# Differential attention output norm: heads kept with tokens on partitions, first pair normalised earlier

## The chip, the cores and the metric

The kernel runs on one core of one Trainium2 chip. The metric is device time in microseconds (us) of one execution of the whole program; lower is better. The program is written in Bass: every engine has its own instruction list, and the engines wait for each other on semaphores.

## The reference, cut to what matters

Two layers, 128 context tokens and 512 latent tokens (640 in all, five tiles of 128). In each layer three token mixers run; only the first, differential attention (branch A), is touched here:

```python
def diff_block(q, k, v, lam):                       # 4 heads, 2 maps each, head width 64, value width 128
    s = jnp.einsum('bqmhd,bsmhd->bmhqs', q, k).astype(jnp.float32) * scale
    p = jax.nn.softmax(s, axis=-1)
    w = (p[:, 0] - lam * p[:, 1]).astype(v.dtype)
    return jnp.einsum('bhqs,bshe->bqhe', w, v)
...
oa = over_query_blocks(lambda qb: diff_block(qb, ak, av, lam), aq)
oa = (rms_norm(oa, p['diff_out_norm']) * (1.0 - lam_init)).reshape(b, t, A_WIDTH)
...
merged = (g[:, :, 0] * (oa @ p['w_branch_a']) + ...)
```

So every head's output (128 values a token) is divided by its root mean square over those 128 values, multiplied by a gain per value channel, and then goes as an operand into the product with `w_branch_a`.

## The kernel before, in words

One plan, a list of steps, is walked by every engine; each engine emits its own instructions for the steps that it takes part in. Within an engine the order is that of the plan. Nothing else sorts the work.

**Attention A.** `attention("A", ...)` goes through 18 score steps, numbered i = 0 to 17, and then two more passes (18, 19) that drain the pipeline. Step i takes one head and one tile of 128 query tokens (the context tile is done for two heads at once: i = 4 for heads 0 and 1, i = 13 for heads 2 and 3). Heads 0 and 1 have their last values step at i = 10. In a pass the plan has, in this order: hooks (if any), `score` of i (TensorE; VectorE takes the row maxima `negmax`), `expo` of i (ScalarE, writes `prob`), `turnp` of i-1 (TensorE turns `prob` into `probT`; ScalarE and VectorE copy), `values` of i-2 (TensorE), `soft` of i (VectorE scales and combines the two maps in `prob`), and pieces of gate products as filler (`gate_quarter`, line L1406 on TensorE), two of the passes in three. TensorE's `score` of i+1 waits for both exponentials of i (`exp_done`), since it overwrites their PSUM banks.

**The norm of a head's output, before.** `values` puts the value channels on partitions and the tokens along the free axis (`oT`). A mean over partitions needs TensorE. For a pair of heads p the steps are:
- `osq`: ScalarE squares the two heads (L1882, into `merged`).
- `ostat`: TensorE multiplies the squares with a column of ones, ten products of one column (L1609); VectorE makes mean plus eps (L2218, L2222); GpSimd takes the power -0.5 (L2375); VectorE puts the ten results on ten diagonal matrices (L2227).
- `obcast`: TensorE multiplies ones with the diagonals, four products of 320 columns (L1619), to spread them over partitions; VectorE scales `oT` in place (L2235).

The hooks put `osq` of pair 0 ahead of pass 16, `ostat` ahead of pass 18 and `obcast` ahead of pass 19. Pair 1 follows the attention: `osq`, `ada`, `ostat`, a gate product (L1384), `obcast`, `ada`, `osplit` (splits `oT` in high and low part for branch A's product), a second gate product, and then branch A's product. `ada` is a small product with conditioning weights (L1259 and L1269) whose result VectorE copies out of PSUM bank 6 (L2020); the gate products write bank 6 too and wait for that copy.

**Weights.** A unit of 1 MB goes by DMA into one of two `raw` slots, in an order written in the plan. ScalarE makes its high part `whi` (L1709) and VectorE its low part `wlo` (L2064), both in halves; the slot's next DMA is issued when `wlo` of the last half is done.

Of the kernel before, what the change touches and what calls it, by code (L numbers as in the profile page):

```python
# [34 lines left out]
ALU = mybir.AluOpType  # L35
# [4 lines left out]
P = 128  # L40
# [9 lines left out]
NT = T // P  # L50
# [41 lines left out]
def build_plan():  # L92
# [9 lines left out]
    def add(kind, **k):  # L102
        plan.append(dict(step=kind, l=at["l"], **k))
# [358 lines left out]
    def mixers(more):  # L462
# [9 lines left out]
        else:  # L472
# [240 lines left out]
def signals(s):  # L713
# [98 lines left out]
    if k == "ostat":  # L812
        return dict(ostat_done=1, oeps_ready=1, omean_ready=1, ors_ready=1, odiag_ready=2)
    if k == "obcast":
        return dict(obc_done=2, o_normed=2)
    if k == "osplit":
# [100 lines left out]
def program(nc, x_ctx, x_lat, c_lat, cache_dk, cache_dv, cache_ckv, cache_kpe, cache_gk, cache_gv, c_ctx,  # L917
# [5 lines left out]
    with ctx:  # L923
# [83 lines left out]

        osquare = merged[:, 0:NH, :]
        odiag = merged[:, NH:2 * NH, :].rearrange("p h (t c) -> p h t c", c=P)

# [195 lines left out]
        def _(pe):  # L1206
# [13 lines left out]
            if True:  # L1220
# [353 lines left out]
                def values(s):  # L1574
# [12 lines left out]
                    turned = probT[:, s["n"] % 2, :, :]  # L1587
                    ms = range(1 if br == "A" else 2)
                    w = P if br == "A" else 64
                    if q == 0:  # L1590
                        for i in range(2):
# [9 lines left out]

                def ostat(s):
                    pe.wait_ge(S["osq_ready"], n("osq_ready"))
# [9 lines left out]
                def obcast(s):  # L1613

                    for j in range(2):
                        h = 2 * s["p"] + j
                        pe.wait_ge(S["odiag_ready"], n("odiag_ready", j - 1))
                        for out, c in halves(j):
                            mm = pe.matmul(out, ones[:, :], merged[:, NH + h, c:c + HALF], start=True, stop=True)  # L1619
                        mm.then_inc(S["obc_done"], 1)  # L1620

                do = dict(params=params, tail=tail, tail_turn=tail_turn, ada=ada, ada_turn=ada_turn, stat=stat, spread=spread, tm=tm, up_both=up_both, gate_part=gate_part, gate_quarter=gate_quarter, gate=gate, branch=branch, wo=wo, up=up, down=down,
                          turnc=turnc, turn=turn, upmm=upmm, score=score, turnp=turnp, values=values, ostat=ostat,
                          obcast=obcast)
                walk(pe, PLAN, do, lambda s: do[s["step"]](s), n)
# [14 lines left out]
        def _(act):  # L1640
# [13 lines left out]
            if True:  # L1654
# [224 lines left out]
                def osq(s):  # L1879
                    act.wait_ge(S["av_read"], n("av_read"))  # L1880
                    for h in (2 * s["p"], 2 * s["p"] + 1):
                        act.activation(osquare[:, h, :], oT[:, h, :], ACT.Square).then_inc(S["osq_ready"], 1)  # L1882

# [22 lines left out]
                def up_out2(s):  # L1906
# [6 lines left out]
                do = dict(params=params, tail=tail, gains=gains_, warm=warm, norm=norm, wo_out=wo_out, down_out=down_out, apply=apply, split=split, acc=acc, tick=tick, turn=turn, turnc=turnc, gate=gate, gate_quarter=gate_quarter, expo=expo,  # L1913
                          turnp=turnp, osq=osq, osplit=osplit, msplit=msplit, up_out=up_out,
                          up_out2=up_out2, cache=cache)
# [8 lines left out]
        def _(dve):  # L1924
# [9 lines left out]
            if True:  # L1934
# [270 lines left out]
                def values(s):  # L2205
                    if not s["last"]:
                        return
                    p = s["p"]
                    dve.wait_ge(S["av_done"], n("av_done", 1))
                    if s["q"] == 0:  # L2210
                        dve.tensor_copy(oT[:, p:p + 2, 0:P], bank(7, 2 * P).rearrange("p (i c) -> p i c", c=P))\
                           .then_inc(S["av_read"], 1)
                    else:
                        dve.tensor_copy(oT[:, p, P:T], bank(7)).then_inc(S["av_read"], 1)

                def ostat(s):
                    d = oden[:, 0, 2 * s["p"]:2 * s["p"] + 2, :]
                    dve.scalar_tensor_tensor(out=orstd[:, :].rearrange("p (j t) -> p j t", j=2), in0=d, scalar=EPS, in1=d, op0=ALU.mult, op1=ALU.mult)\  # L2218
                       .then_inc(S["oeps_ready"], 1)
                    dve.wait_ge(S["oeps_ready"], n("oeps_ready", 1))  # L2220
                    dve.wait_ge(S["ostat_done"], n("ostat_done", 1))
                    dve.scalar_tensor_tensor(out=omean[:, :], in0=bank(0, 2 * NT), scalar=1.0 / VD,  # L2222
                                             in1=orstd[:, :], op0=ALU.mult, op1=ALU.add)\
# [7 lines left out]
                def obcast(s):  # L2231
                    for j in range(2):
                        h = 2 * s["p"] + j
                        dve.wait_ge(S["obc_done"], n("obc_done", j + 1))
                        dve.scalar_tensor_tensor(out=oT[:, h, :], in0=oT[:, h, :], scalar=dgain[:, 0:1], in1=run(j),  # L2235
                                                 op0=ALU.mult, op1=ALU.mult).then_inc(S["o_normed"], 1)

# [62 lines left out]
                def up_out(s):  # L2300
                    u = n.turn * 2 + s["a"] + s["f0"]
                    for j, v in enumerate((va, vg)):
# [11 lines left out]
                        for a, b in ((0, SEQ), (SEQ, T)):  # L2314
# [5 lines left out]
                do = dict(gains=gains_, ada_row=ada_row, tail_mod=tail_mod, next_mod=next_mod, mod=modulation, mod_pair=mod_pair, keep=keep, norm=norm, apply=apply, split=split, tick=tick, flush=flush, score=score,  # L2320
                          soft=soft, turnp=turnp, values=values, ostat=ostat, obcast=obcast, osplit=osplit, merge=merge,
                          msplit=msplit, zero=zero, wo_out=wo_out, wo_out2=wo_out2, down_out=down_out,
# [120 lines left out]
```

## Time and profile before

| | us |
|---|---|
| median of 3 runs | 2561.24 |
| the 3 runs | 2559.7, 2561.24, 2568.17 |
| span of the profiled execution | 2558.3 |

The span is from the first to the last instruction of one execution that the hardware profiler took; that execution's own time is not among the three. Engines: PE is TensorE (PEld its weight loads), DVE is VectorE, ACT is ScalarE, POOL is GpSimd, SPq is the queue from which SyncE issues DMAs. In a row of the timeline stand: start (us), duration, engine, line, operation, output<-inputs, shapes, how many instructions in it; in square brackets the engine's idle time before it and what ended it. An fp32 product counts as two instructions, a transpose as one.

### The profile page before, as it was taken

The numbers are of one execution on the slowest core, as the hardware profiler recorded it, in microseconds if no ns is written. First come the engines' busy times: TensorE is split into PE (matmuls) and PEld (weight loads), VectorE is DVE, ScalarE is ACT, GpSimd is POOL, SyncE is SP. The second block draws the span as 40 slices with busy tenths as digits, with TensorE's granted clock in tenths as the row PEclk, the third lists the DMA queues.
The fourth block names the chain that finished last, engine by engine and source line by source line (L and its number), as shares of the span: only waits on it lengthen the run. The fifth ranks groups of instructions, "written<-read, shape, count | busy, mean of one in ns | idle before, by whom it ended". The sixth has DMA issues, their size and how long they took to land.

```text
span 2558.3 us, 42837 instructions
## 1 busy us (share of the span) xinstructions
PE 2477.1 (97%) x17115; PEld 2255.8 (88%) x17115; DVE 1356.2 (53%) x2405; ACT 972.9 (38%) x1713; POOL 406.4 (16%) x362
## 2 busy tenths in 40 slices
PE   7999999999999999999999999999999999999998
PEld 5878977798799999999977789778978999999998
DVE  4675366736755454245447743775476554533442
ACT  5453255424534432133244523553344243322332
POOL 0500022033020221022004001221310202210220
PEclk8999999999999999999999999999999999999999
DMA  7312232422132222322332012321310412222222
GB/s 241 98 34 67 60 108 82 133 88 60 31 119 67 66 71 73 87 66 70 101 102 74 18 67 73 94 99 59 95 34 24 143 50 80 64 74 79 82 58 82
DMA packets 252833, 202.80 MB, mean 79 GB/s; under 512 B 9876, under 2 KB 235910, under 8 KB 252678
## 3 DMA queue, kind: packets, MB, share of 16 engines
q1 hardware_dynamic: 245574, 197.67, 25.5%
q10 hardware_dynamic: 7104, 2.95, 0.4%
q8 instruction: 111, 1.82, 0.3%
q14 instruction: 44, 0.36, 0.0%
HBM read 196.50 MB, written 4.10 MB: 78 GB/s over the span
## 4 chain that ended last, share of the span: by engine, by line
PE 88%; DVE 4%; ACT 3%; issue 1%; DMA 1%; SPq 1%; POOL 1%; ACTq 0%; POOLq 0%; DVEq 0%
PE ps L1384 48%; PE ps L1406 8%; PE ps L1557 6%; PE ps L1571 4%; PE ps L1598 4%; PE ps L1369 3%; PE ps L1371 3%; PE ps L1370 3%; PE ps L1453 1%; PE ps L1496 1%; ACT prob L1842 1%; PE ps L1259 1%; PE ps L1513 1%; PE ps L1516 1%; DVE wlo L2064 1%
## 5 line engine op out<-in xcount | busy, mean ns | idle before, releaser
L2064 DVE TENSOR_TENSOR wlo<-raw,whi 128x1024 fp32r<-128x1024 f32 (+4 forms) x284 | 357.3, 1258 | 435.9 <-ACT whi L1709 434.4
L1384 PE MATMUL ps<-hhi,whi 128*128 128x320 f32 x1856 | 425.1, 310 | 7.5 <-DVE wlo L2064 3.8
L1384 PE MATMUL ps<-hlo,whi 128*128 128x320 f32 x1856 | 423.6, 309 | 0.0
L1384 PE MATMUL ps<-hhi,wlo 128*128 128x320 f32 x1856 | 423.1, 309 | 0.0
L1709 ACT ACTIVATE whi<-raw 128x1024 fp32r<-128x1024 f32 (+4 forms) x284 | 277.7, 978 | 378.8 <-PE ps L1384 294.9
L1384 PEld LDWEIGHTS ps<-hhi,whi 128*128 128x128 f32 x1856 | 309.9, 188 | 9.8 <-DVE wlo L2064 5.1
L1384 PEld LDWEIGHTS ps<-hlo,whi 128*128 128x128 f32 x1856 | 311.0, 188 | 0.0
L1384 PEld LDWEIGHTS ps<-hhi,wlo 128*128 128x128 f32 x1856 | 311.0, 188 | 0.0
L2364 POOL TENSOR_TENSOR rstd<-smean,mhalf 128x4 f32<-128x4 f32 (+3 forms) x96 | 114.5, 1195 | 549.1 <-DVE smean L2125 548.3
L2149 DVE TENSOR_REDUCE negmax<-ps 128x1 f32<-128x640 f32 x192 | 150.9, 819 | 63.4 <-PE ps L1557 62.3
L1406 PE MATMUL ps<-hhi,whi 128*128 128x320 f32 x512 | 176.8, 345 | 1.5 <-issue 1.5
L1842 ACT ACTIVATE prob<-ps,negmax 128x640 f32<-128x640 f32 x192 | 150.5, 791 | 68.2 <-DVE negmax L2149 68.2
L2388 POOL TENSOR_TENSOR va<-va,vg 128x640 f32<-128x640 f32 x44 | 74.8, 1699 | 638.7 <-ACT vg L1908 638.7
L1384 PE MATMUL ps<-ahi,whi 128*128 128x320 f32 x704 | 160.9, 309 | 4.5 <-DVE wlo L2064 3.9
L1384 PE MATMUL ps<-ahi,wlo 128*128 128x320 f32 x704 | 160.5, 308 | 0.0
L1384 PE MATMUL ps<-alo,whi 128*128 128x320 f32 x704 | 160.3, 309 | 0.0
L1406 PE MATMUL ps<-hhi,wlo 128*128 128x320 f32 x512 | 158.5, 310 | 0.0
L1406 PE MATMUL ps<-hlo,whi 128*128 128x320 f32 x512 | 158.3, 309 | 0.0
L1852 ACT ACTIVATE probT<-ps 128x512 f32<-128x512 f32 (+1 forms) x172 | 88.2, 513 | 170.3 <-PE ps L1571 170.3
L1369 PE MATMUL ps<-whi,hhi 128*128 128x512 f32 (+2 forms) x400 | 146.3, 366 | 1.1 <-ACT vC L1746 0.9
L1371 PE MATMUL ps<-whi,hlo 128*128 128x512 f32 (+2 forms) x400 | 144.4, 361 | 0.0
L1370 PE MATMUL ps<-wlo,hhi 128*128 128x512 f32 (+2 forms) x400 | 144.0, 360 | 0.0
(249 smaller groups left out, 4321.9 us busy)
## 6 DMA issues: line engine op xcount, KB each, us to landing
raw<-in_w_up SPq DMA_DIRECT2D x88, 512.0 KB, 5.0
raw<-in_w_in SPq DMA_DIRECT2D x40, 1024.0 KB, 5.3
raw<-in_w_ada SPq DMA_DIRECT2D x29, 1024.0 KB, 5.3
raw<-in_w_down SPq DMA_DIRECT2D x16, 768.0 KB, 4.7
raw<-in_w_down SPq DMA_DIRECT2D x16, 640.0 KB, 4.5
adaw<-in_w_ada SPq DMA_DIRECT2D x8, 1024.0 KB, 11.2
raw<-in_w_o SPq DMA_DIRECT2D x8, 1024.0 KB, 5.7
raw<-in_w_branch_a SPq DMA_DIRECT2D x4, 1024.0 KB, 5.0
```

Source lines behind the costliest of these rows:

```text
L1369: pe.matmul(out, hhi[:, kt, c], wh, start=kt == 0, stop=False)
L1370: pe.matmul(out, hhi[:, kt, c], wl, start=False, stop=False)
L1371: mm = pe.matmul(out, hlo[:, kt, c], wh, start=False, stop=kt == KD - 1)
L1384: mm = pe.matmul(out, w[:, sub, c], m[:, kt, o:o + HALF], start=first and i == 0 and a == 0, stop=last and i == len(ks) - 1 and a == 2)
L1406: mm = pe.matmul(bank(6)[:, OFF:], w[:, s["sub"], c], m[:, kt, o:o + HALF], start=kt == a == 0, stop=kt == KD - 1 and a == 2)
L1557: mm = pe.matmul(out, qt[:, q * P:(q + 1) * P], kt[:, SEQ + c:SEQ + c + HALF], start=True, stop=True)
L1571: mm = pe.transpose(bank(bk)[:, i * P:(i + 1) * P], src, ident[:, :])
L1709: act.activation(dst(whi), src, ACT.Copy).then_inc(S["hi_ready"], 1)
L1842: act.activation(prob[:, slot + m, :], run(m), ACT.Exp, bias=negmax[:, at], accum_out=sums)\
L2064: dve.tensor_tensor(dst(wlo), src, dst(whi).bitcast(F32), ALU.subtract).then_inc(S["lo_ready"], 1)
L2149: dve.tensor_reduce(negmax[:, slot + m:slot + m + 1], run(m), AX.X, ALU.max, negate=True)\
L2364: pool.tensor_tensor(rstd[:, par, 0:heads], smean[:, par, 0:heads], mhalf[:, 0:heads], ALU.pow)\
```

## The change

- `values` of branch A swaps its operands: the turned probabilities are the stationary operand and the values the moving one, so that tokens come out on partitions. The result is kept in `oS`, which lies in the first half of `merged`; the squares lie in its second half. `oT` is written only when the head is turned.
- The sum of squares is a `tensor_reduce` on VectorE along the free axis, two a pair; TensorE has no part in `ostat` any more.
- The scaling by the inverse root is a `tensor_tensor` on VectorE, in place in `oS`, two a pair.
- A new step `oturn` replaces `obcast`: ten transposes of 128x128 on TensorE, then ScalarE copies PSUM to `oT` and applies the gain, two activations a pair.
- The hooks of pair 0 move: `osq` ahead of pass 12 (was 16), `ostat` ahead of pass 14 (was 18), `oturn` ahead of pass 18 (`obcast` was ahead of 19).

```diff
-                  {-2: [dict(kind="osq", p=0)], 0: [dict(kind="ostat", p=0)], 1: [dict(kind="obcast", p=0)]})
+                  {-6: [dict(kind="osq", p=0)], -4: [dict(kind="ostat", p=0)], 0: [dict(kind="oturn", p=0)]})
         add("osq", p=1)
         ada()
         add("ostat", p=1)
         gate()
-        add("obcast", p=1)
+        add("oturn", p=1)
         ada()
...
# TensorE
+                def oturn(s):
                     pe.wait_ge(S["exp_done"], n("exp_done"))
                     pe.wait_ge(S["csub_ready"], n("csub_ready"))
                     pe.wait_ge(S["o_normed"], n("o_normed"))
-                    for i in range(2 * NT):
-                        t = i % NT
-                        mm = pe.matmul(bank(0)[:, i:i + 1], osquare[:, 2 * s["p"] + i // NT, t * P:(t + 1) * P], ones[:, 0:1],
-                                       start=True, stop=True)
-                    mm.then_inc(S["ostat_done"], 1)
...
+                        pe.wait_ge(S["o_scaled"], n("o_scaled", j - 1))
+                        for t in range(NT):
+                            mm = pe.transpose(line(j, P, off=t * P), by_tile(oS, h)[:, t, :], ident[:, :])
+                        mm.then_inc(S["oturn_done"], 1)
# ScalarE
+                def oturn(s):
+                    for j in range(2):
+                        act.wait_ge(S["oturn_done"], n("oturn_done", j + 1))
+                        act.activation(oT[:, 2 * s["p"] + j, :], line(j), ACT.Identity, scale=dgain[:, 0:1]).then_inc(S["o_normed"], 1)
# VectorE, ostat
+                    for j in range(2):
+                        dve.wait_ge(S["osq_ready"], n("osq_ready", j - 1))
+                        dve.tensor_reduce(omean[:, j * NT:(j + 1) * NT], by_tile(osquare, 2 * s["p"] + j), AX.X, ALU.add)\
+                           .then_inc(S["osum_ready"], 1)
                     dve.wait_ge(S["oeps_ready"], n("oeps_ready", 1))
-                    dve.wait_ge(S["ostat_done"], n("ostat_done", 1))
...
                     dve.wait_ge(S["ors_ready"], n("ors_ready", 1))
                     for j in range(2):
-                        dve.tensor_tensor(odiag[:, 2 * s["p"] + j, :, :], ident[:, :].unsqueeze(1).to_broadcast([P, NT, P]),
-                                          orstd[:, j * NT:(j + 1) * NT].unsqueeze(2).to_broadcast([P, NT, P]), ALU.mult)\
-                           .then_inc(S["odiag_ready"], 1)
+                        x = by_tile(oS, 2 * s["p"] + j)
+                        dve.tensor_tensor(x, x, orstd[:, j * NT:(j + 1) * NT].unsqueeze(2).to_broadcast([P, NT, P]), ALU.mult)\
+                           .then_inc(S["o_scaled"], 1)
```

VectorE in attention A between passes 13 and 14. Before, `soft` of 13 is followed at once by the maxima of 14 (in the changed kernel the same lines stand six further down):

```order
L2167 TENSOR_TENSOR prob<-prob,crden 128x256
L2170 TENSOR_TENSOR prob<-prob 128x256
L2149 TENSOR_REDUCE negmax<-ps 128x1 x2
L2214 COPY oT<-ps 128x512
L2182 RECIPROCAL rden<-oden 128x1
```

And of the change, at the same place:

```order
L2173 TENSOR_TENSOR prob<-prob,crden 128x256
L2176 TENSOR_TENSOR prob<-prob 128x256
L2224 SCALAR_TENSOR_TENSOR orstd<-oden 128x10
L2228 TENSOR_REDUCE omean<-merged 128x5 x2
L2232 SCALAR_TENSOR_TENSOR omean<-omean,orstd 128x10
L2238 TENSOR_TENSOR merged<-merged,orstd 128x640 x2
L2155 TENSOR_REDUCE negmax<-ps 128x1 x2
L2220 COPY merged<-ps 128x512
L2188 RECIPROCAL rden<-oden 128x1
```

Six instructions of pair 0's `ostat` now stand between `soft` of 13 and the maxima of 14, with GpSimd's power between the fourth and the fifth.

TensorE behind the gate piece of pass 17 (L1406, in the changed kernel L1409). Before:

```order
L1406 MATMUL ps<-hhi,wlo 128x320
L1609 MATMUL ps<-ones,merged 128x1 x10
L1571 MATMUL ps<-ident,prob 128x128 x5
L1598 MATMUL ps<-probT,vA 128x128 x5
L1406 MATMUL ps<-hhi,whi 128x320
```

And of the change:

```order
L1409 MATMUL ps<-hhi,wlo 128x320
L1621 MATMUL ps<-ident,merged 128x128 x10
L1574 MATMUL ps<-ident,prob 128x128 x5
L1598 MATMUL ps<-vA,probT 128x128 x5
L1409 MATMUL ps<-hhi,whi 128x320
```

In the place of pair 0's ten one-column products stand its ten transposes, ahead of the last turn of the probabilities.

TensorE one gate piece later, up to the first gate product behind the attention. Before:

```order
L1406 MATMUL ps<-hlo,whi 128x320
L1406 MATMUL ps<-hhi,wlo 128x320
L1619 MATMUL ps<-merged,ones 128x320 x4
L1598 MATMUL ps<-probT,vA 128x128 x5
L1259 MATMUL ps<-raw,cpad 32x256 x8
L1609 MATMUL ps<-ones,merged 128x1 x10
L1384 MATMUL ps<-hhi,whi 128x320 x2
```

And of the change:

```order
L1409 MATMUL ps<-hlo,whi 128x320
L1409 MATMUL ps<-hhi,wlo 128x320
L1598 MATMUL ps<-vA,probT 128x128 x5
L1262 MATMUL ps<-raw,cpad 32x256 x8
L1387 MATMUL ps<-hhi,whi 128x320 x2
```

Pair 0's four products with diagonals are gone, and so are pair 1's one-column products; pair 1's ten transposes stand behind the gate product, where its four products with diagonals stood.

## Rows read from the trace of the kernel before

**Rows 1.** The page: busy time, share of the span, instructions.
```profile
PE 2477.1 (97%) x17115; PEld 2255.8 (88%) x17115; DVE 1356.2 (53%) x2405; ACT 972.9 (38%) x1713; POOL 406.4 (16%) x362
```

**Rows 2.** Timeline of layer 1, VectorE: end of pass 13, maxima of 14.
```profile
1457.10 0.69 DVE L2159 TENSOR_REDUCE oden<-prob 128x4 f32<-128x512 f32 x1 [0.51 <-ACT prob L1836]
...
1458.74 0.42 DVE L2170 TENSOR_TENSOR prob<-prob 128x256 f32<-128x256 f32 x1
1459.81 1.55 DVE L2149 TENSOR_REDUCE negmax<-ps 128x1 f32<-128x640 f32 x2 [0.65 <-PE ps L1557]
```

**Rows 3.** Timeline of layer 1, ScalarE and TensorE: passes 14 and 15.
```profile
1459.99 1.28 PE L1598 MATMUL ps<-probT,vA 128*128 128x128 f32 x10
1462.39 1.35 PE L1557 MATMUL ps<-kA,qA 64*128 64x320 f32 x8 [1.12 <-ACT prob L1842]
...
1460.67 0.79 ACT L1842 ACTIVATE prob<-ps,negmax 128x640 f32<-128x640 f32 x1 [1.69 <-DVE negmax L2149]
```

**Rows 4.** Timeline of layer 1, ScalarE ahead of pass 12.
```profile
1449.47 0.44 ACT L1827 ACTIVATE gated<-ps 128x320 f32<-128x320 f32 x1 [0.39 <-PE ps L1406]
1451.61 0.79 ACT L1842 ACTIVATE prob<-ps,negmax 128x640 f32<-128x640 f32 x1 [1.69 <-DVE negmax L2149]
```

**Rows 5.** Timeline of layer 1: squares, statistics and diagonals of pair 1.
```profile
1486.13 1.36 ACT L1882 ACTIVATE merged<-oT 128x640 f32<-128x640 f32 x2 [3.57 <-DVE oT L2214]
...
1490.05 0.17 DVE L2222 SCALAR_TENSOR_TENSOR omean<-ps,orstd 128x10 f32<-128x10 f32 x1 [3.12 <-PE ps L1609]
1492.29 1.56 DVE L2227 TENSOR_TENSOR merged<-ident,orstd 128x640 f32<-128x640 f32 x2 [2.07 <-POOL orstd L2375]
1493.77 1.22 DVE L2064 TENSOR_TENSOR wlo<-raw,whi 128x1024 fp32r<-128x1024 f32 x1
```

**Rows 6.** Timeline of layer 1, TensorE after the last score.
```profile
1476.31 2.29 PE L1609 MATMUL ps<-ones,merged 128*128 128x1 f32 x20
1478.46 0.74 PE L1571 MATMUL ps<-ident,prob 128*128 128x128 f32 x5
...
1481.93 2.33 PE L1619 MATMUL ps<-merged,ones 128*128 128x320 f32 x8
...
1484.09 1.28 PE L1598 MATMUL ps<-probT,vA 128*128 128x128 f32 x10
...
1485.30 1.07 PE L1259 MATMUL ps<-raw,cpad 128*32 128x256 f32 x16
...
1502.73 0.54 PE L1384 MATMUL ps<-hhi,whi 128*128 128x320 f32 x2 [1.96 <-DVE wlo L2064]
```

**Rows 7.** Timeline of layer 1: the weight unit ahead of the second gate product.
```profile
1495.01 0.37 SPq L1172 DMA_DIRECT2D raw<-in_w_branch_a  x1
...
1499.98 1.06 ACT L1709 ACTIVATE whi<-raw 128x1024 fp32r<-128x1024 f32 x1 [2.15 <-DMA raw<-in_w_branch_a]
...
1501.07 1.23 DVE L2064 TENSOR_TENSOR wlo<-raw,whi 128x1024 fp32r<-128x1024 f32 x1 [0.92 <-ACT whi L1709]
1502.21 0.42 DVE L2020 COPY ada_rows<-ps 128x256 f32<-128x256 f32 x1
```

**Rows 8.** Timeline of layer 0, TensorE at the same places.
```profile
211.97 2.29 PE L1609 MATMUL ps<-ones,merged 128*128 128x1 f32 x20
...
219.17 2.31 PE L1619 MATMUL ps<-merged,ones 128*128 128x320 f32 x8
...
240.51 0.53 PE L1384 MATMUL ps<-hhi,whi 128*128 128x320 f32 x2 [0.95 <-DVE wlo L2064]
```

**Rows 9.** Stretches: length, busy (count) of PE, PEld, DVE, ACT, POOL, granted clock, DMA.
```profile
205.00:210.00 5.00, 5.00 (x39) 4.18 (x38) 4.01 (x8) 3.07 (x7) 0.00 (x0) 1.00 0.00 0
...
216.00:218.00 2.00, 2.00 (x10) 2.00 (x9) 1.39 (x2) 0.00 (x0) 0.58 (x1) 0.50 0.00 0
...
820.00:822.00 2.00, 0.61 (x5) 0.56 (x5) 1.37 (x3) 1.97 (x4) 0.00 (x0) 1.00 0.00 0
822.00:824.00 2.00, 2.00 (x11) 2.00 (x10) 1.70 (x3) 1.97 (x4) 0.00 (x0) 0.60 0.03 8
```

More of the change, by code:

```diff
@@ L812, in signals @@
     if k == "ostat":
-        return dict(ostat_done=1, oeps_ready=1, omean_ready=1, ors_ready=1, odiag_ready=2)
-    if k == "obcast":
-        return dict(obc_done=2, o_normed=2)
+        return dict(osum_ready=2, oeps_ready=1, omean_ready=1, ors_ready=1, o_scaled=2)
+    if k == "oturn":
+        return dict(oturn_done=2, o_normed=2)
     if k == "osplit":
@@ L1006, in program, with by_tile @@
         ps = ctx.enter_context(nc.psum_tensor("ps", [P, 8 * 512], F32))
-        osquare = merged[:, 0:NH, :]
-        odiag = merged[:, NH:2 * NH, :].rearrange("p h (t c) -> p h t c", c=P)
+        oS = merged[:, 0:NH, :]
+        osquare = merged[:, NH:2 * NH, :]
+        def by_tile(x, h):
+            return x[:, h, :].rearrange("p (t c) -> p t c", c=P)
         squared = adaT[:, 0, 0:D]
@@ L1587, in values @@
                     turned = probT[:, s["n"] % 2, :, :]
-                    ms = range(1 if br == "A" else 2)
-                    w = P if br == "A" else 64
-                    if q == 0:
+                    ms, w = range(2), 64
+                    if br == "A":
+                        for i in range(2 if q == 0 else 1):
+                            out = bank(7)[:, i * P:(i + 1) * P] if q == 0 else bank(7)[:, (q - 1) * P:q * P]
+                            ks = (0,) if q == 0 else range(1, NT + 1)
+                            for k in ks:
+                                mm = pe.matmul(out, turned[:, i if q == 0 else k - 1, :], v(p + i, 0, k),
+                                               start=k == ks[0], stop=k == ks[-1])
+                    elif q == 0:
                         for i in range(2):
@@ L1606, in ostat @@
                     pe.wait_ge(S["o_normed"], n("o_normed"))
-                    for i in range(2 * NT):
-                        t = i % NT
-                        mm = pe.matmul(bank(0)[:, i:i + 1], osquare[:, 2 * s["p"] + i // NT, t * P:(t + 1) * P], ones[:, 0:1],
-                                       start=True, stop=True)
-                    mm.then_inc(S["ostat_done"], 1)
-                def obcast(s):
                     for j in range(2):
                         h = 2 * s["p"] + j
[L1617 to L1620, printed above, removed]
+                        pe.wait_ge(S["o_scaled"], n("o_scaled", j - 1))
+                        for t in range(NT):
+                            mm = pe.transpose(line(j, P, off=t * P), by_tile(oS, h)[:, t, :], ident[:, :])
+                        mm.then_inc(S["oturn_done"], 1)
                 do = dict(params=params, tail=tail, tail_turn=tail_turn, ada=ada, ada_turn=ada_turn, stat=stat, spread=spread, tm=tm, up_both=up_both, gate_part=gate_part, gate_quarter=gate_quarter, gate=gate, branch=branch, wo=wo, up=up, down=down,
-                          turnc=turnc, turn=turn, upmm=upmm, score=score, turnp=turnp, values=values, ostat=ostat,
-                          obcast=obcast)
+                          turnc=turnc, turn=turn, upmm=upmm, score=score, turnp=turnp, values=values, oturn=oturn)
                 walk(pe, PLAN, do, lambda s: do[s["step"]](s), n)
@@ L1881, in osq @@
                     for h in (2 * s["p"], 2 * s["p"] + 1):
-                        act.activation(osquare[:, h, :], oT[:, h, :], ACT.Square).then_inc(S["osq_ready"], 1)
+                        act.activation(osquare[:, h, :], oS[:, h, :], ACT.Square).then_inc(S["osq_ready"], 1)
+                def oturn(s):
+                    for j in range(2):
+                        act.wait_ge(S["oturn_done"], n("oturn_done", j + 1))
+                        act.activation(oT[:, 2 * s["p"] + j, :], line(j), ACT.Identity, scale=dgain[:, 0:1]).then_inc(S["o_normed"], 1)
                 def osplit(s):
@@ L1913, in _ @@
                 do = dict(params=params, tail=tail, gains=gains_, warm=warm, norm=norm, wo_out=wo_out, down_out=down_out, apply=apply, split=split, acc=acc, tick=tick, turn=turn, turnc=turnc, gate=gate, gate_quarter=gate_quarter, expo=expo,
-                          turnp=turnp, osq=osq, osplit=osplit, msplit=msplit, up_out=up_out,
+                          turnp=turnp, osq=osq, oturn=oturn, osplit=osplit, msplit=msplit, up_out=up_out,
                           up_out2=up_out2, cache=cache)
@@ L2207, in values @@
                         return
-                    p = s["p"]
+                    p, to = s["p"], oS if s["br"] == "A" else oT
                     dve.wait_ge(S["av_done"], n("av_done", 1))
                     if s["q"] == 0:
-                        dve.tensor_copy(oT[:, p:p + 2, 0:P], bank(7, 2 * P).rearrange("p (i c) -> p i c", c=P))\
+                        dve.tensor_copy(to[:, p:p + 2, 0:P], bank(7, 2 * P).rearrange("p (i c) -> p i c", c=P))\
                            .then_inc(S["av_read"], 1)
                     else:
-                        dve.tensor_copy(oT[:, p, P:T], bank(7)).then_inc(S["av_read"], 1)
+                        dve.tensor_copy(to[:, p, P:T], bank(7)).then_inc(S["av_read"], 1)
                 def ostat(s):
@@ L2320, in _ @@
                 do = dict(gains=gains_, ada_row=ada_row, tail_mod=tail_mod, next_mod=next_mod, mod=modulation, mod_pair=mod_pair, keep=keep, norm=norm, apply=apply, split=split, tick=tick, flush=flush, score=score,
-                          soft=soft, turnp=turnp, values=values, ostat=ostat, obcast=obcast, osplit=osplit, merge=merge,
+                          soft=soft, turnp=turnp, values=values, ostat=ostat, osplit=osplit, merge=merge,
                           msplit=msplit, zero=zero, wo_out=wo_out, wo_out2=wo_out2, down_out=down_out,
```

11 lines of the change are left out of this document (2 added, 9 removed).

## The prediction

> **What bounds the kernel now.** I read the page first: TensorE is busy for 97% of the span [rows 1]. A microsecond counts only if it comes off TensorE's own list or off a wait that TensorE has. The change touches some 60 us in each of the two layers: attention A from pass 12 on and the stretch up to the second gate product. So I read the timeline of that place engine by engine, layer 1 first.
>
> In the passes of the attention there is a ring over three engines. VectorE takes the maxima of a pass, ScalarE, which sat idle for 1.69 us until the first maximum came [rows 3], makes the exponentials, and TensorE's next score waits for both of them. At pass 15 TensorE had nothing to fill in and waited 1.12 us for the exponentials of 14 [rows 3]. VectorE is the head of the ring: after `soft` of 13 it ended at 1459.16 (1458.74 + 0.42), and the maxima of 14 began at 1459.81, 0.65 us later, when the scores were there [rows 2]. So at pass 14 VectorE has 0.65 us to spare, and whatever more is put there moves the maxima, the exponentials, the scores of 15 and all that follows.
>
> After the last score TensorE has no gap up to the first `ada` at 1485.30. There the norm of pair 0 is paid in TensorE's own time: the one-column products from 1476.31 to 1478.46, the diagonals from 1481.93 to 1484.09 [rows 6]. Then a chain sets the end of the stretch: squares of pair 1, statistics, diagonals, the `wlo` that stands behind them in VectorE's list (1493.77, [rows 5]), the DMA that this `wlo` releases (1495.01), its `whi` (1499.98), its `wlo` (1501.07), the copy of `ada`'s rows (1502.21 + 0.42 = 1502.63) [rows 7]; the second gate product starts 0.10 later, at 1502.73 [rows 6]. The row names `wlo` as what ended the wait; the copy came last, and the product needs the bank that it empties.
>
> **The change part by part.**
>
> *Swapped operands of `values`.* Still five products of 128 columns in ten instructions, and the same copies. The last copy of the turned probabilities is a pass old by then, so that it makes no difference which operand they are. Zero.
>
> *`osq` of pair 0, now ahead of pass 12.* 1.36 us on ScalarE [rows 5]. Its gate activation ends at 1449.91 and the exponential starts at 1451.61, so 1.70 are free [rows 4]: covered with 0.3 to spare. Without that cover it would cost at most the 1.36.
>
> *`ostat` of pair 0, now ahead of pass 14.* On VectorE, in order: the small eps instruction 0.2 (one of its kind took 0.17 [rows 5]); two reductions, each over 640 elements. The nearest rows are 0.69 for 512 elements from SBUF and 1.55 for two over 640 from PSUM [rows 2]; I take 1.5, bounds 1.4 and 1.8. From the mean through GpSimd's power to the scaling 2.24 (1490.05 to 1492.29), of which 2.07 is spent waiting for it; the scaling has the shape of the diagonals, 1.48 for two (1492.29 to 1493.77) [rows 5]. With 0.1 for the two handovers, 5.5 us that begin at 1459.2. The maxima of 14 then start at 1464.7 in place of 1459.8: **4.9 us later**. Queued behind are both exponentials of 14, and the scores of 15 behind those. No gate piece stands there, so TensorE has nothing to do meanwhile. Its gap grows from 1.12 to 6.0 us, and all of the 4.9 is lost, in both layers: +9.8 (bounds 9.4 to 10.4).
>
> *Clock.* In layer 0 the one-column products are followed by a stretch at a granted clock of 0.50, 1.2 GHz [rows 9]. From them to the diagonals it takes 7.20 us there and 5.62 in layer 1, where the same products left the clock alone [rows 6, 8]: a fall costs 1.58. Elsewhere 2 us in which TensorE was busy for only 0.61 came just ahead of a stretch at 0.60 [rows 9]. A gap of 6 us should do that too, in both layers. Part of the low stretch would lie in the gap itself, so I take 1.0 each, between 0 and 1.58: +2.0.
>
> The Trainium skill's page "TensorE: Matmul & The Clock Gate", section on the HAM clock gate, has the throttled state as the default, released by activity and coming back when the engine idles; by it both gaps would end at the low clock, as I assume. Its part on PE-mode transposes says that they do not count as busy in the same way, which speaks against the change, since it sets ten more beside five (a rival, below). No row isolates them; in the attention, where every pass has such a turn of five, the clock stays at 1.00 [rows 9].
>
> *Pair 0 after the last score.* Off TensorE's list: 2.15 (one-column products) and 2.16 (diagonals). On it: ten transposes. Five took 0.6 (1478.46 to 1479.04; the row's 0.74 contains overlap with the next [rows 6]); ten in a run I take at 1.2, between 1.1 and, at the price of `values` products, 2.4. Gain 3.1, bounds 1.9 and 3.2. ScalarE's two copies, some 1.4, stand ahead of its copy of the last turned probabilities, but their reader comes only behind a `values` step and a gate piece: hidden.
>
> *Pair 1.* Everything starts 3.1 earlier. From squares to mean before: 1486.13 to 1490.05, 3.92 [rows 5], through TensorE. Now the first square (0.7), the wait behind the copy of `ada`'s rows and eps (0.42 in [rows 7]; to 0.9 in all), two reductions 1.5, handover: 2.45. That saves 1.45. From the mean on, the chain is as before: 2.24, 1.48, `wlo`, DMA, `whi`, `wlo`, copy. So the second gate product starts 3.1 + 1.45 = **4.55 us earlier** in layer 1, relative to the last gate piece. TensorE's own list is shorter still (2.2 for the one-column products and 1.2 of idle time ahead of them), but that only makes its wait for the weights longer, from 2.0 to about 4.5. What is late next is again the DMA's unit, not TensorE.
>
> Layer 0 has the same chain, but from 211.97 to 240.51, 28.54 against 26.42 in layer 1 [rows 6, 8], because of the two falls of the clock behind one-column products. These products go, so layer 0 should come to the same length: 4.55 + 2.1 = 6.65. Both layers: -11.2 (bounds -8.8 and -11.6).
>
> **Sum**, on the profiled span of 2558.3: -11.2 + 9.8 + 2.0 = +0.6. The span lies 2.9 below the median of the runs, and the profiled execution's own time is not listed; I add the difference to the median: 2561.24 + 0.6, about 2561.8. The gain behind the attention is real and the stall in it eats it.
>
> **The rivals.**
>
> *The steps between the passes are free* (faster). That would be so if VectorE's work at pass 14 fell into its idle times. It idles in pieces, 0.51 and 0.65 us are those shown [rows 2], and the list is in order: the block, with GpSimd's 2 us in it, stands ahead of the maxima. If a later pass gave it back all the same, the time is 2561.2 - 11.2 = 2550. For it speaks only that VectorE is busy for 53%. Chance 0.09.
>
> *The clock stays low* (slower). If a gap of 6 us keeps TensorE at 1.2 GHz for some 10 us of work in each layer, half of it is lost: 5 each in place of 1. Then -11.2 + 9.8 + 10 = +8.6, 2570. It decides from a loss of 4.6 a layer on. Against it: where the clock fell in layer 0 it was back at the diagonals (7.20 less 5.62 is all that was lost). Chance 0.10.
>
> *The gain behind the attention stays away*, because something else in the chain of weights holds the second gate product: then only the 3.1 a layer of pair 0 and layer 0's clock count, -8.3 + 9.8 + 2 = +3.5, 2564.7. Chance 0.13.
>
> *The transposes pull the clock down* (no change, but near the edge). If ten and five transposes in a run did what the one-column products did, at four places (two a layer) and at 1.58 each, 6.3 more: -11.2 + 9.8 + 2.0 + 6.3 = +6.9, 2568. It is what the skill's sentence on transposes would lead to. Chance 0.06.
>
> *The forecast*: 0.62. With all its bounds it reaches from -2.2 (-11.6 + 9.4) to +4.8 (-8.8 + 10.4 + 3.2), 2559 to 2566; the three runs alone are 8.5 us apart, so 2556 to 2568 for its own range.
>
> **How the numbers follow.** A measurement of this kernel can tell about 0.3%, 7.7 us, from no change: faster is below 2553.5, slower above 2569. The forecast, the third and the fourth rival lie within, 0.81 together, of which I give 0.02 to either side for the scatter of the runs: same 0.77. Faster 0.11, slower 0.12. The range of 8 in 10 takes in part of both outer cases: 2553 to 2569.
>
> **What the changed kernel's profile would show.** VectorE's maxima of pass 14 about 5.5 us behind the end of `soft` 13, with an idle time of 2.07 for GpSimd in between; TensorE idle for some 6 us ahead of the scores of pass 15, in both layers; a granted clock below 1 in or just behind that gap, and none behind the place where the one-column products were; from the last gate piece of pass 17 to the second gate product 21.9 us in both layers; a wait of 4 to 5 us ahead of that product, whose source is the DMA of `w_branch_a`. I am wrong if the gap at pass 15 is under 3 us, if the reductions take much more than 0.8 each, or if the low clock lasts.

## The result

The changed kernel is slower, by a small amount that is clear of the scatter. Its median is 2569.24 us (20 runs, 2563.76 to 2571.58) against 2565.36 us (20 runs, 2558.56 to 2569.17) for the kernel before; the ratio is 1.0017, 95% interval 1.0010 to 1.0024, so some 4.4 us (the medians differ by 3.9). The forecast was 2561.8 with a range of 2553 to 2569; the measured median lies just above it. The profiled spans are 2563.6 and 2558.3 us; of the changed kernel the profiled execution's own time is known, 2565.44.

The page of the changed kernel, busy time of the engines:

```profile
PE 2466.1 (96%) x17043; PEld 2247.5 (88%) x17043; DVE 1355.3 (53%) x2405; ACT 978.2 (38%) x1721; POOL 406.4 (16%) x362
```

TensorE has 11.0 us less to do than in [rows 1] and the program takes longer: what was taken off its list came back as waits, and as work at a lower clock.

The timeline of layer 1, VectorE and GpSimd, between passes 13 and 14, which answers to [rows 2]:

```profile
1461.75 0.42 DVE L2176 TENSOR_TENSOR prob<-prob 128x256 f32<-128x256 f32 x1
1462.09 0.16 DVE L2224 SCALAR_TENSOR_TENSOR orstd<-oden 128x10 f32<-128x10 f32 x1
1462.17 1.53 DVE L2228 TENSOR_REDUCE omean<-merged 128x5 f32<-128x640 f32 x2
1463.82 0.17 DVE L2232 SCALAR_TENSOR_TENSOR omean<-omean,orstd 128x10 f32<-128x10 f32 x1
1464.07 1.95 POOL L2378 TENSOR_TENSOR orstd<-omean,mhalf 128x10 f32<-128x10 f32 x1 [69.30 <-DVE omean L2232]
1466.06 1.56 DVE L2238 TENSOR_TENSOR merged<-merged,orstd 128x640 f32<-128x640 f32 x2 [2.07 <-POOL orstd L2378]
1467.54 1.55 DVE L2155 TENSOR_REDUCE negmax<-ps 128x1 f32<-128x640 f32 x2
```

The whole block of pair 0 stands ahead of the maxima of pass 14, which start 5.37 us behind the end of `soft` (1462.17 to 1467.54). TensorE at the same place and up to the second gate product, answering to [rows 3] and [rows 6]:

```profile
1463.00 1.28 PE L1598 MATMUL ps<-vA,probT 128*128 128x128 f32 x10
1470.10 2.51 PE L1560 MATMUL ps<-kA,qA 64*128 64x320 f32 x8 [5.82 <-ACT prob L1843]
...
1477.22 1.35 PE L1560 MATMUL ps<-kA,qA 64*128 64x320 f32 x8
...
1486.82 1.25 PE L1621 MATMUL ps<-ident,merged 128*128 128x128 f32 x10
...
1492.54 1.07 PE L1262 MATMUL ps<-raw,cpad 128*32 128x256 f32 x16
...
1494.20 0.53 PE L1387 MATMUL ps<-hhi,whi 128*128 128x320 f32 x2 [0.59 <-DVE ada_rows L2026]
...
1508.48 0.87 PE L1387 MATMUL ps<-hhi,whi 128*128 128x320 f32 x2 [4.37 <-DVE wlo L2070]
```

There are two gaps, 5.82 us ahead of the scores of pass 15 and 4.37 ahead of the second gate product. Behind the first, the same eight products take 2.51 us in place of 1.35; behind the second the first pair takes 0.87 in place of 0.54. The stretches of layer 1 (columns as in [rows 9]; a granted clock of 1.00 is 2.4 GHz, 0.50 is 1.2 GHz) say why:

```profile
1464.00:1470.00 6.00, 0.28 (x3) 0.09 (x1) 3.62 (x5) 1.61 (x5) 1.95 (x1) 0.96 0.00 0
1470.00:1472.00 2.00, 1.90 (x8) 1.19 (x8) 1.27 (x3) 0.32 (x2) 0.00 (x0) 0.50 0.00 0
...
1474.00:1476.00 2.00, 2.00 (x10) 2.00 (x9) 1.55 (x6) 2.00 (x6) 0.00 (x0) 0.50 0.00 0
1476.00:1478.00 2.00, 2.00 (x14) 1.66 (x14) 1.75 (x2) 0.59 (x1) 0.00 (x0) 0.90 0.00 0
1504.00:1508.00 4.00, 0.11 (x1) 0.02 (x1) 1.18 (x2) 2.27 (x4) 0.00 (x0) 0.89 1.06 362
1508.00:1510.00 2.00, 1.52 (x6) 1.55 (x7) 2.00 (x5) 1.29 (x3) 0.00 (x0) 0.50 0.08 26
...
1512.00:1514.00 2.00, 2.00 (x10) 2.00 (x9) 0.00 (x0) 0.00 (x0) 0.00 (x0) 0.52 0.00 0
1514.00:1516.00 2.00, 2.00 (x16) 2.00 (x14) 0.00 (x0) 0.00 (x0) 0.00 (x0) 1.00 0.00 0
```

Over these gaps the clock is still high on average (0.96, 0.89). It is at 0.50 when the work starts again, and stays there until about 1476 and 1514. In layer 1 most of the low stretch fell on work, against what I had assumed. In layer 0 it was otherwise at pass 15: the wait is as long, but the clock had fallen earlier in it and was back sooner, so that more than half of the low stretch lay in the gap.

```profile
203.51 2.50 PE L1560 MATMUL ps<-kA,qA 64*128 64x320 f32 x8 [5.82 <-ACT prob L1843]
```

```profile
200.00:203.00 3.00, 0.00 (x0) 0.00 (x0) 3.00 (x5) 1.20 (x3) 0.00 (x0) 0.50 0.00 0
203.00:205.00 2.00, 1.49 (x6) 1.10 (x8) 1.36 (x4) 0.73 (x3) 0.00 (x0) 0.50 0.00 0
205.00:207.00 2.00, 2.00 (x11) 1.14 (x10) 0.95 (x2) 0.09 (x1) 0.00 (x0) 0.59 0.00 0
207.00:209.00 2.00, 2.00 (x17) 1.96 (x15) 1.49 (x5) 2.00 (x6) 0.00 (x0) 1.00 0.00 0
```

The fall cost pass 15 of layer 0 1.37 us (5.65 in place of 4.28) and that of layer 1 2.84 (7.12). How long the low clock falls on work thus differs from place to place in one execution.

Where the second wait comes from: the chain of weights in layer 1, answering to [rows 5] and [rows 7].

```profile
1493.38 1.36 ACT L1883 ACTIVATE merged<-merged 128x640 f32<-128x640 f32 x2 [1.40 <-DVE merged L2220]
...
1495.80 0.17 DVE L2232 SCALAR_TENSOR_TENSOR omean<-omean,orstd 128x10 f32<-128x10 f32 x1
1498.04 1.56 DVE L2238 TENSOR_TENSOR merged<-merged,orstd 128x640 f32<-128x640 f32 x2 [2.07 <-POOL orstd L2378]
1499.52 1.22 DVE L2070 TENSOR_TENSOR wlo<-raw,whi 128x1024 fp32r<-128x1024 f32 x1
...
1500.76 0.37 SPq L1175 DMA_DIRECT2D raw<-in_w_branch_a  x1
...
1505.73 1.06 ACT L1710 ACTIVATE whi<-raw 128x1024 fp32r<-128x1024 f32 x1 [2.14 <-DMA raw<-in_w_branch_a]
...
1506.82 1.23 DVE L2070 TENSOR_TENSOR wlo<-raw,whi 128x1024 fp32r<-128x1024 f32 x1 [6.08 <-ACT whi L1710]
1507.96 0.42 DVE L2026 COPY ada_rows<-ps 128x256 f32<-128x256 f32 x1
```

The weight split stands behind the norm in VectorE's list, its DMA behind the split, and the copy that frees bank 6 behind the next split. TensorE's list got shorter, this chain did not get as much shorter. The second gate product does not read the unit that arrives at 1505.73: in the plan its own weights are those split at 1499.52. It waits for that unit only because the copy of `ada`'s rows stands behind its split. To put the copy ahead of that split was not tried.

Cut at the same events in both profiles (score starts of TensorE, start of the second gate product, start of ScalarE's read of it), in us, layer 0 / layer 1:

| part | before | after | difference, both layers | forecast |
|---|---|---|---|---|
| scores of 14 to scores of 15 | 3.95 / 3.96 | 8.65 / 8.65 | +9.4 | +9.8 |
| scores of 15 to scores of 16 | 4.28 / 4.28 | 5.65 / 7.12 | +4.2 | +2.0 |
| scores of 16 to second gate product | 38.19 / 36.06 | 31.20 / 31.26 | -11.8 | -11.2 |
| second gate product to its read | 7.31 / 7.31 | 8.83 / 9.77 | +4.0 | 0 |
| sum | | | +5.8 | +0.6 |

### The profile page after: what moved, and what is told of

The parts are those of the page before. It is cut to its first block, busy times and chain, and to the rows that moved or that the text cites. A ratio compares the mean times of both kernels' runs of the same rounds, so it can differ in the third digit from the quotient of the medians.

```text
span 2563.6 us, 42701 instructions
## 1 busy us (share of the span) xinstructions
PE 2466.1 (96%) x17043; PEld 2247.5 (88%) x17043; DVE 1355.3 (53%) x2405; ACT 978.2 (38%) x1721; POOL 406.4 (16%) x362
## 4 chain that ended last, share of the span: by engine, by line
PE 88%; DVE 5%; ACT 3%; DMA 1%; issue 1%; POOL 1%; SPq 1%; POOLq 0%; DVEq 0%; ACTq 0%
PE ps L1387 48%; PE ps L1409 8%; PE ps L1560 6%; PE ps L1574 4%; PE ps L1372 3%; PE ps L1374 3%; PE ps L1373 3%; PE ps L1608 3%; PE ps L1499 1%; PE ps L1456 1%; PE ps L1598 1%; PE ps L1262 1%; ACT prob L1843 1%; PE ps L1516 1%; PE ps L1519 1%
## 5 line engine op out<-in xcount | busy, mean ns | idle before, releaser
L1409 PE MATMUL ps<-hhi,whi 128*128 128x320 f32 x512 | 176.9, 345 | 1.5 <-issue 1.5
L1409 PE MATMUL ps<-hhi,wlo 128*128 128x320 f32 x512 | 158.5, 310 | 0.0
L1409 PE MATMUL ps<-hlo,whi 128*128 128x320 f32 x512 | 158.3, 309 | 0.0
```

What stands on the lines that cost most here:

```text
L1409: mm = pe.matmul(bank(6)[:, OFF:], w[:, s["sub"], c], m[:, kt, o:o + HALF], start=kt == a == 0, stop=kt == KD - 1 and a == 2)
```

## The experiments

My theory, G: the cost of the move is the gap at pass 15 and the clock that falls behind it; and there is a second fall, behind the longer wait ahead of the second gate product. Rivals: M, the new arithmetic or the swapped operands cost the time wherever they stand; S, the stall costs but not the clock. Each ratio below is to the kernel before, timed together with the run, and has its 95% interval behind it. "Stage" is the time from the scores of pass 13 to the read of the second gate product, both layers together, in the profiled execution: 113.8 us before, 119.6 in the changed kernel.

**1. Pair 0's steps at their old places, new arithmetic kept.**

```diff
-                  {-6: [dict(kind="osq", p=0)], -4: [dict(kind="ostat", p=0)], 0: [dict(kind="oturn", p=0)]})
+                  {-2: [dict(kind="osq", p=0)], 0: [dict(kind="ostat", p=0)], 1: [dict(kind="oturn", p=0)]})
```

> The changed kernel with the hooks of pair 0 where they were before: squares ahead of pass 16, statistics and scaling ahead of pass 18, transposes ahead of pass 19. It undoes the move and keeps the new arithmetic. Theory G (the move makes a gap of 5.8 us in TensorE at pass 15, with a low clock behind it): the gap is gone in both layers (-9.8 us of stall, -4.2 of clock), and some 2.4 us a layer come back behind the last score, where VectorE's block is now waited for: about 9 us below the changed kernel, ratio to the kernel before 0.998. Rival M (the new arithmetic or the swapped operands cost the time, wherever they stand): no faster than the changed kernel, ratio 1.001 to 1.002. Rival S (stall but no effect of the clock): about 5 us below the changed kernel, ratio 1.000.

Median 2556.6, ratio 0.9967 (0.9954 to 0.9980); stage 110.0. Faster than the changed kernel and than the one before, and by more than G said (0.998): the new arithmetic is a gain, only its place was not. M falls. TensorE's timeline has the price of the old place, a wait of 1.15 us for the scaling:

```profile
1481.08 1.08 PE L1621 MATMUL ps<-ident,merged 128*128 128x128 f32 x7 [1.15 <-DVE merged L2238]
```

**2. The pieces of pair 0 spread over the passes.** `ostat` is cut into five VectorE pieces, each ahead of a pass's `soft`, where VectorE waits for the exponentials anyway, with passes between the mean and the scaling.

```diff
-                  {-6: [dict(kind="osq", p=0)], -4: [dict(kind="ostat", p=0)], 0: [dict(kind="oturn", p=0)]})
+                  {-6: [dict(kind="osq", p=0)], 0: [dict(kind="oturn", p=0)]},
+                  mid={-6: [dict(kind="osum", p=0, j=0)], -5: [dict(kind="osum", p=0, j=1)], -4: [dict(kind="omean", p=0)],
+                       -2: [dict(kind="oscale", p=0, j=0)], -1: [dict(kind="oscale", p=0, j=1)]})
...
             turn_part(i - 1, 2)
+            for step in mid.get(i - len(seq), ()):
+                add(**step)
             if i < len(seq):
                 add("soft", **seq[i])
```

> The changed kernel with pair 0's statistics cut into five pieces, each in an idle time of VectorE ahead of the soft step of its pass: first sum in pass 12, second in 13, eps and mean in 14, the scalings in 16 and 17, so that nothing waits for GpSimd; pair 1 is unchanged. Theory G: no gap at pass 15 and no low clock there, the gain behind the attention kept: 14 us below the changed kernel, 10 below the one before, ratio 0.996. The gap of 4.4 us ahead of the second gate product stays, with its low clock. Rival M: ratio 1.001 or more. Rival S: 10 below the changed kernel, ratio 0.998.

Median 2557.1, ratio 0.9963 (0.9949 to 0.9976), stage 106.7. VectorE in pass 16 of layer 1:

```profile
1470.79 0.28 DVE L2220 COPY probT<-ps 128x128 f32<-128x128 f32 x1
1470.99 0.82 DVE L2254 TENSOR_TENSOR merged<-merged,orstd 128x640 f32<-128x640 f32 x1
1471.88 0.16 DVE L2200 RECIPROCAL rden<-oden 128x1 f32<-128x1 f32 x1
```

The scaling fills the time in which the reciprocal waited, and the scores of 15 follow those of 14 after 3.95 us, as before the change. The stage is 3.3 us shorter than in the first run, but the medians of the two are alike. Over their timed runs the mean granted clock was 0.9876 here and 0.9896 there; around 808 to 830 us, outside the stage, the granted clock averaged 0.69 in this one's profile and 0.92 in the other's, and from 2060 to 2085 us 0.80 and 0.93. Why it falls more there was not tried.

**3. The weight split early.** The split of the unit that the second gate product reads is put ahead of pair 1's squares, so that it and the DMA that it releases no longer stand behind the norm. The gap at pass 15 stays.

```diff
         queue_ada(1)
-        swap_last(-2, -1)
+        order[-2], order[-1] = order[-1], order[-2]
...
+        prefetch(2)
         add("osq", p=1)
```

> The changed kernel with the split of one weight unit (its whi and wlo) moved ahead of pair 1's squares, so that the DMA of the next unit is issued some 5 us earlier; the gap at pass 15 stays. Theory G: the second gate product no longer waits 4.4 us, but about 2, and the clock does not fall behind it: 2 us a layer of wait and 1.6 to 2.5 us a layer of clock, 8 below the changed kernel, ratio 0.9985. Rival S: 4 below the changed kernel, ratio 1.000. Rival M: nothing, since TensorE's wait there costs nothing that is not given back: ratio 1.0017.

Median 2563.45, ratio 0.9996 (0.9987 to 1.0005), stage 116.7. The wait ahead of the second gate product went from 4.30 and 4.37 to 2.12 in both layers, while the one ahead of the first grew from 0.59 to 1.30; the read of the product came 8.82 and 8.84 us behind its start. So in layer 0 the clock cost as much as before, in layer 1 less; the forecast that it would not fall was wrong. Pass 15 took 6.92 and 6.96 us, though its wait was the same as in the changed kernel, where it took 5.65 and 7.12. S's number (1.000) lies in the interval, G's (0.9985) just below it, M's (1.0017) far above: the ratio alone would speak for S, but the profile does not, since both reads come 1.5 us later than the 7.31 of the full clock. What is left of the wait is no longer the DMA's: in layer 1 the unit's `whi` follows at once on ScalarE's two copies of pair 1's turned heads.

```profile
1502.11 1.47 ACT L1889 ACTIVATE oT<-ps,dgain 128x640 f32<-128x640 f32 x2
1503.46 1.06 ACT L1711 ACTIVATE whi<-raw 128x1024 fp32r<-128x1024 f32 x1
```

**4. Both.** Runs 2 and 3 together.

```diff
+        prefetch(2)
         add("osq", p=1)
-        add("ostat", p=1)
+        add("osum", p=1, j=0)
+        add("osum", p=1, j=1)
+        add("omean", p=1)
+        add("oscale", p=1, j=0)
+        add("oscale", p=1, j=1)
```

> Both: pair 0's pieces spread over the passes as in the second run, and the weight split early as in the third. Theory G: neither gap, no low clock at either place: 22 below the changed kernel, 18 below the one before, ratio 0.993. Rival S: 14 below the changed kernel, ratio 0.996. Rival M: 1.001.

Median 2548.91, ratio 0.9935 (0.9921 to 0.9950), stage 102.1. G's number (0.993); S's (0.996) and M's lie outside. But that no low clock would be left was wrong again: a wait of TensorE ahead of the second gate product remains, and the product is read 8.84 us behind its start in both layers, where it takes 7.31 at the full clock:

```profile
1490.70 0.53 PE L1400 MATMUL ps<-hhi,whi 128*128 128x320 f32 x2 [2.12 <-DVE wlo L2083]
```

**5. TensorE kept busy in the gap at pass 15.** The stall stays, the idle time doesn't. The products' result is read by nobody.

```diff
                     q, br, p = s["q"], s["br"], s["p"]
+                    if br == "A" and s["n"] == 15:
+                        bank6_free()
+                        for _ in range(22):
+                            pe.matmul(bank(6)[:, 0:P], ident[:, :], xT[:, 0, 0:P], start=True, stop=True)
```

> The changed kernel, in which TensorE computes 22 products of 128 columns with a result that nobody reads (some 5.3 us) in the gap ahead of pass 15's scores, in both layers. The wait for VectorE stays as it is, only TensorE isn't idle in it. Theory G: the granted clock stays at 1.00 there, and passes 15 to 16 take 4.3 us in place of 5.65 (layer 0) and 7.1 (layer 1): 4 us below the changed kernel, ratio to the kernel before 1.000. Rival S (the clock costs nothing): as the changed kernel, ratio 1.0017, or up to 1 us above it. Rival M: the same as rival S.

Median 2563.45, ratio 0.9998 (0.9989 to 1.0007), stage 114.9, 4.6 below the changed kernel. TensorE's timeline and two stretches of it in layer 1:

```profile
1461.74 5.08 PE L1538 MATMUL ps<-xT,ident 128*128 128x128 f32 x44
1467.74 1.35 PE L1564 MATMUL ps<-kA,qA 64*128 64x320 f32 x8 [0.92 <-ACT prob L1847]
...
1472.02 1.35 PE L1564 MATMUL ps<-kA,qA 64*128 64x320 f32 x8
```

```profile
1467.00:1469.00 2.00, 1.26 (x8) 0.69 (x8) 1.53 (x4) 0.96 (x3) 0.00 (x0) 1.00 0.00 0
1469.00:1471.00 2.00, 1.97 (x17) 1.89 (x16) 1.94 (x5) 1.02 (x3) 0.00 (x0) 1.00 0.00 0
```

The scores of 15 still come 8.66 us behind those of 14, but the clock stays at 1.00 and pass 15 takes 4.28 us in both layers, as before the change, in place of 5.65 and 7.12. More work made the kernel faster. S falls: the stall and the clock are two costs, 9.4 and 4.2. Most of the rest of the 4.6 lies behind the second gate product, which is read 0.6 us sooner over both layers in this profile.

**6. Both gaps filled.** As 5, with 16 such products ahead of the second gate product.

```diff
                 def gate(s):
+                    if s["b"] == 0 and s["g"] == 5:
+                        pe.wait_ge(S["pta_copied"], n("pta_copied"))
+                        for _ in range(16):
+                            pe.matmul(bank(4)[:, 0:P], ident[:, :], xT[:, 0, 0:P], start=True, stop=True)
                     gate_part(s).then_inc(S["sub_done"], 1)
```

> As the run before, with 16 more such products (some 3.9 us) ahead of the second gate product, where TensorE waits 4.3 us for weights. Theory G: no fall of the clock behind either gap: 8 us below the changed kernel, ratio 0.9985. Rivals S and M: as the changed kernel, ratio 1.0017.

Median 2557.73, ratio 0.9973 (0.9963 to 0.9983), stage 111.6.

```profile
1502.19 0.54 PE L1387 MATMUL ps<-hhi,whi 128*128 128x320 f32 x2 [0.76 <-DVE wlo L2078]
```

```profile
1502.00:1504.00 2.00, 1.81 (x12) 1.84 (x13) 2.00 (x4) 1.00 (x2) 0.00 (x0) 1.00 0.02 7
1504.00:1506.00 2.00, 2.00 (x16) 2.00 (x15) 1.02 (x2) 0.00 (x0) 0.00 (x0) 1.00 0.00 0
```

The product runs at the full clock and is read after 7.31 us in both layers. With both stalls in place and no fall of the clock at either, the change is a gain of 0.27%, somewhat more than G said (0.9985).

**7. The kernel before with the early split.** The edit of run 3 on the old code.

> The kernel before, with the same early split of the weight unit as in the third run. It shows what that edit is worth without the change. Theory G: the second gate product waited only 0.95 and 1.96 us, and VectorE's scaling of the heads stands ahead of the next split, so about 1 us in all is to be had: ratio 0.9995 to 1.000. Rival (the early weights are a gain of their own, and the change has no part in it): as much as in the third run, 8 us, ratio 0.997.

Median 2565.62, ratio 1.0005 (0.9993 to 1.0018). The edit is worth nothing without the change, as expected: TensorE's wait there is 0.95 us in both layers. The stage is 115.9 us, 2.1 above that of the kernel before.

**8. Old places and early split.** The edits of runs 1 and 3.

> Pair 0's steps at their old places (first run) together with the early split (third run). Gaps theory: the pass-15 gap is absent and the wait ahead of the second gate product goes from 4.4 to 2.1 us; some 5 us below the first run, ratio to the kernel before 0.995, and 3 us above the spread version with the early split, since that also hides pair 0's VectorE block. If the spread brings nothing beyond removing the gap (as the first two runs' equal medians suggest), the same time as that version, 0.9935.

Median 2551.95, ratio 0.9956 (0.9941 to 0.9971), stage 106.3. That is the first number expected (0.995); the second, run 4's 0.9935, lies outside the interval, though run 4's own interval reaches up to 0.9950. The stage is 4.3 us above run 4's: the spread is worth more than the removal of the gap.

**9. Run 4 with 8 unread products ahead of the second gate product** (the edit of run 6 with 8 in place of 16).

> The spread version with the early split, with 8 unread products (1.9 us) in the 2.1 us for which TensorE still waits ahead of the second gate product. Gaps theory: a wait of 2.1 us still brought a stretch of 3.4 us at the low clock behind it in both layers of that version's profile; without it 1.6 us a layer less: 3 below, 2546, ratio 0.9925. If a wait of 2 us isn't what lowers the clock there: no change, 0.9935.

Median 2546.16, ratio 0.9933 (0.9918 to 0.9948), stage 99.0 against 102.1. In the profile the product is read 3 us earlier over both layers; in ratio the two kernels can't be told apart, and the interval takes in both numbers expected. What shows the clock at work is the profile: the product is read 7.3 us behind its start in both layers, in place of 8.84. It is the fastest profiled stage of all, 14.8 us below the kernel before.

**10. Run 2 with 16 unread products there.**

> The spread version (second run) with 16 unread products in the gap of 4.4 us ahead of the second gate product; the weights come late as in the changed kernel. Gaps theory: the stretches of 6.8 us at the low clock behind that gap are gone in both layers, 5 to 6 us below the second run, 2551, ratio 0.994. If the late weights themselves and not the clock are the cost: as the second run, 0.9963.

Median 2549.34, ratio 0.9950 (0.9935 to 0.9965). The interval takes in both numbers expected, 0.994 and 0.9963; the profile decides. The stage is 102.1 against 106.7, and 4.3 of the 4.5 us lie between the start of the second gate product and its read (7.32 us in both layers, in place of 9.74 and 9.17): the late weights stayed, the low clock behind them went.

## Why the prediction was wrong

The measured median is 7.4 us above the forecast of 2561.8. Of that 4.1 are the reference: the median of the three runs that I added to was 2561.24, that of 20 runs is 2565.36. The other 3.3 are the change: +3.9 between the medians, against +0.6. That lies inside the bounds that my terms add up to (-2.2 to +4.8), but not for the reasons given there.

**Right.** The stall: the maxima of 14 start 5.37 us behind `soft`, forecast 5.5, and the gap is 5.82, forecast 6.0. That none of it comes back: +9.4 of +9.8. That the squares, the swap and ScalarE's copies are covered: passes 12 and 13 take 4.85 and 4.21 us in both kernels. The ten transposes: forecast 1.2, measured 1.09 (1486.82 to 1487.91). The gain behind the attention: -11.8, forecast -11.2; both layers now take the same 31.2 us, as forecast for layer 0, whose one-column products had cost clock. The chain that sets the second gate product, 21.6 and 21.7 us behind the last gate piece of pass 17, forecast 21.9; and the wait of 4 to 5 us ahead of it: 4.30 and 4.37.

**The step that failed** is where I costed that wait: "that only makes its wait for the weights longer, from 2.0 to about 4.5". A wait that TensorE has anyway seemed free. But the clock fell there in both layers, +4.0 us in the profile (1.52 and 2.46), a term that my sum has at nothing; run 6, against run 5, took 3.4 us of the stage back by filling that wait alone. I had asked of the gap at pass 15 whether it lowers the clock and not of the one that the change widens at the other end.

**A term mis-sized.** The fall at pass 15: 1.0 each, bounds 0 to 1.58, measured 1.37 and 2.84 by pass 15's length, 4.2 in place of 2.0, all of which run 5 took back. The bound of 1.58 came from falls behind one-column products; in the kernel before, the clock is at 0.50 for some 3.4 us at each of these, in the changed one for some 6.8 at each gap of pass 15. That part of the low stretch would lie in the gap held in layer 0 (3.7 of the 6.8 us), and there the size was near. In layer 1 it began only 0.5 us ahead of the work and lasted through nearly all of pass 15.

**Against the median.** The four parts add up to +5.8 in the profiled pair, and the ratio says +4.4. Both profiled executions were among the faster ones of their kernel: that of the changed one took 2565.44 against its median of 2569.24, and the span of the one before, 2558.3, has a mean clock of 0.990, while of 29 timed runs of that kernel those at 0.990 or above took 2558.6 to 2563.9 us, those at 0.986 or below 2567.6 to 2569.5. My sum took layer 1's one-column products as harmless because they were so in one execution. In run 7's profile, with the same products, layer 1 has a low stretch there too (0.50 from 1491.5 to 1497.5), and the stage is 115.9 us in place of 113.8. How often that happens was not counted.

The Trainium skill's page "TensorE: Matmul & The Clock Gate" has in its section on the HAM clock gate that idling brings the throttled state back. This case agrees: the clock is at 0.50 when work starts behind both gaps, and stays at 1.00 where a gap is filled, at the first in run 5 and at both in run 6. The same page says in its part on PE-mode transposes that they do not count as busy in the same way. Amid dense work they did not lower the clock here: at the ten and five transposes of the changed kernel (1486.82) it was at 1.00 in both layers. Nor did the other ten, ahead of the second gate product, where the wait behind them was filled (runs 6, 9 and 10). That rival fell, and the free block too: the kernel is not at 2550. Whether these ten help the clock to fall when a wait follows them no run shows.

The slower rival had the right sign and in layer 1 the right size, 5.3 us (2.84 + 2.46) against its 5, but by two falls at two gaps, not by one that lasts. In layer 0 it was 2.9. That its time, 2570, is nearer to the measured 2569.2 than the forecast's is luck: it takes the reference that was 4.1 us too low.

## What to carry to other kernels

Moving a block of an in-order engine into a loop cost its whole length here but for the engine's 0.65 us to spare; it costs nothing if each piece fits an idle time of that engine and no piece waits for a third one. In one block it cost 4.7 us a layer, in five pieces nothing at pass 15. Where TensorE is the bound, price each wait twice, once as time and once as work at half the clock behind it, and that holds for a wait that only grows because TensorE's own list got shorter. Shortening one engine's list moves the end to whatever chain was just behind it, here split, DMA, split, copy: look for the item in it that can be issued earlier. Spread pieces and the early split turn the change from 1.0017 into 0.9935.

## What the runs showed of the hardware

- TensorE's clock fell within two like gaps of 5.8 us at different points: in layer 0 3.7 us ahead of the work, in layer 1 0.5 us ahead of it (0.96 over 1464 to 1470). The work paid 1.37 and 2.84 us. Unread products in the gap (22 of them, 5.08 us) kept it at 1.00 and gave both back.
- A wait of 2.12 us ahead of the second gate product came with a low clock there in runs 3, 4 and 8, and not in run 9, where it was filled. Waits of 1.30 us ahead of the first gate product (runs 3 and 4) and of 1.12 us at pass 15 (run 4) did not, and neither did the 1.96 us ahead of the second gate product in layer 1 of the kernel before. Other work stands ahead of that one, so the difference of 0.16 us is not shown to be what decides.
- One-column products (2.29 us, TensorE busy throughout) were followed by 0.50 in layer 0 of the kernel before, not in layer 1 of the same execution.
- Most of the scatter between the 29 runs of the kernel before, 11 us, goes with the mean granted clock, from 0.991 down to 0.985.
